# Seven block products for both projections of the attention outputs, in pairs of feature tiles, in banks 4 to 7

**Profiler page.** How to read it: one execution, slowest core, us unless ns; L and a number is a source line. 1 busy time by engine, 2 the same in 40 slices (tenths; PEclk the granted TensorE clock), 3 DMA queues, 4 the chain that set the end, 5 groups by cost and what they waited for, 6 DMA issues and landing times.

```text
span 760.6 us, 14324 instructions
## 1 busy us (share of the span) xinstructions
PE 705.2 (93%) x5335; PEld 458.3 (60%) x5335; DVE 410.1 (54%) x1164; ACT 206.2 (27%) x564; POOL 123.9 (16%) x130
## 2 busy tenths in 40 slices
PE   5999999999988978789998999879999999999996
PEld 2444444645555645466675766547878888886452
DVE  2197899578566757554564564551644343422134
ACT  0401215455233434333333342331100101010111
POOL 0244340140031230311303101230000000000000
PEclk9999999999999999899999999989999999999999
DMA  8999999730679999976674875996210303017011
GB/s 311 414 411 417 421 393 324 303 136 15 231 267 318 311 367 327 339 270 222 227 248 147 306 268 191 319 319 268 101 66 0 111 1 110 1 47 315 28 45 40
DMA packets 60438, 170.27 MB, mean 224 GB/s; under 512 B 7537, under 2 KB 11786, under 8 KB 53586
## 3 DMA queue, kind: packets, MB, share of 16 engines
q1 hardware_dynamic: 50770, 120.97, 44.3%
q0 software_dynamic: 9600, 48.38, 16.3%
HBM read 164.99 MB, written 8.52 MB: 228 GB/s over the span
## 4 chain that ended last, share of the span: by engine, by line
PE 84%; DMA 5%; issue 4%; DVE 3%; SPq 2%; another core or an unknown queue 1%; ACT 1%; DVEq 0%; ACTq 0%
PE bank L799 14%; PE bank L1347 11%; PE bank L1384 7%; PE bank L1392 7%; PE bank L1197 7%; PE bank L1086 4%; PE bank L1181 4%; PE bank L1166 3%; PE bank L1065 3%; PE bank L959 3%; PE bank L1073 3%; PE bank L1133 2%; PE bank L1379 2%; PE bank L1143 2%; DMA ring<-latent 1%
## 5 line engine op out<-in xcount | busy, mean ns | idle before, releaser
L799 PE MATMUL bank<-W,XG 128*128 128x494 f32 x256 | 113.0, 591 | 3.3 <-DMA W<-w_attn 3.3
L660 POOL DMA_INDIRECT KRR<-krT,idxi x64 | 61.6, 962 | 235.2 <-PE bank L1170 220.4
L799 PEld LDWEIGHTS bank<-W,XG 128*128 128x128 f32 x256 | 48.4, 196 | 55.2 <-issue 54.3
L1413 ACT ACTIVATE projP<-bank 128x128 f32<-128x128 f32 (+5 forms) x79 | 30.9, 393 | 120.4 <-PE bank L1347 49.6
L1197 PE MATMUL bank<-W 128*128 128x260 f32 x256 | 60.4, 389 | 0.0
L1413 ACT ACTIVATE W<-bank 128x512 f32<-128x512 f32 (+2 forms) x68 | 39.6, 582 | 70.1 <-PE bank L1133 12.5
L1586 ACT ACTIVATE projP<-bank,projP 128x128 f32<-128x128 f32 (+3 forms) x96 | 49.8, 524 | 29.9 <-DVE projP L2047 29.2
L2328 DVE TENSOR_TENSOR projP<-projP,bank 128x260 f32<-128x260 f32 x49 | 20.3, 425 | 65.2 <-PE bank L1347 65.2
L2047 DVE CUSTOM_DVE_ANT_0 bank<-bank,maskb 128x128 f32<-128x128 f32 (+3 forms) x96 | 45.8, 509 | 14.7 <-PE bank L1065 9.8
L1197 PEld LDWEIGHTS bank<-W 128*128 128x128 f32 x256 | 47.3, 190 | 10.4 <-issue 3.2
L660 POOL DMA_INDIRECT ring<-cmp,idxi x32 | 38.7, 1210 | 74.9 <-DVE VV L1758 52.8
(11 more groups left out here) (388 smaller groups left out, 1098.5 us busy)
## 6 DMA issues: line engine op xcount, KB each, us to landing
ring<-latent SPq DMA_DIRECT2D x200, 256.0 KB
XG<-latent SPq DMA_DIRECT2D x56, 256.0 KB
W<-w_gate SPq DMA_DIRECT2D x12, 1024.0 KB, 4.6
W<-w_attn SPq DMA_DIRECT2D x16, 494.0 KB, 8.8
ring<-w_out SPq DMA_DIRECT2D x2, 2048.0 KB
o_win<-win SPq DMA_DIRECT2D x1, 4088.0 KB
XG<-xT SPq DMA_DIRECT2D x4, 520.0 KB, 8.2
W<-xT SPq DMA_DIRECT2D x1, 2080.0 KB, 13.7
```

The source lines that it names most:

```text
L660: pool.indirect_dma_start(out=dst, out_offset=None, in_=src, in_offset=bass.IndirectOffsetOnAxis(ap=idxi[:, col:col + 1], axis=0)).then_in ...
L799: mm = pe.matmul(bank[2 * (u % 2) + n][:, 0:GW], XG[:, k * TOK + tl * P:k * TOK + (tl + 1) * P], w_part(half, k, n), start=(k == 0), stop= ...
L1413: return act.activation(dst, src, ACT.Copy, scale=scale)
```

**Starting point.**

| | before |
|---|---|
| median of three runs | 760.99 us |
| the profiled execution: its own time, its span | 762.38 us, 760.6 us |
| TensorE matmul, busy | 705.2 us (93%) |
| VectorE, busy | 410.1 us (54%) |
| ScalarE, busy | 206.2 us (27%) |
| mean granted TensorE clock | 0.971 |
| chain of waits: share of TensorE | 84% |
| of that the gate pairs' products (L1347), the projections (L1384), the output tiles (L1392) | 11%, 7%, 7% |

**Task.**

```python
def _merge_out(x, o_a, o_lat, gates, w_kv_up, w_proj_a, w_proj_b, w_out, norm_post):
    ga, gb, ma, mb = gates
    ...
    pa = (o_a * jax.nn.silu(ga)) @ w_proj_a        # 520 x 512 by 512 x 1024
    pb = (o_b * jax.nn.silu(gb)) @ w_proj_b        # 520 x 512 by 512 x 1024
    h = jax.nn.sigmoid(ma) * pa + jax.nn.sigmoid(mb) * pb
    return x + _rmsnorm(h @ w_out, norm_post)      # 520 x 1024 by 1024 x 1024
```

**Change tried.** The projections are computed by the same seven products as the gates, in pairs of feature tiles, with the 512 features of the attention output split in two. `PAIRED` now holds the projection pairs too, and `GATE_PAIRS` those of the gates. Projections use banks 4 to 7, gates and output tiles banks 0 to 3; within a quarter the order is both tiles of `pb`, then both of `pa`. VectorE makes sums of the attention outputs once for each projection, and sums of the weight blocks for each pair. The gate is applied to whole tiles of 520 once the products are added, no longer from the banks by halves.

```diff
         first_product, shared = c_(HALF), c_(HALF)
+        spare = c_(1008)
+        ONE_SUM = 2 * HALF
+        PROJ_IN = {"pb": [W[:, 8256 + i * ONE_SUM:8256 + (i + 1) * ONE_SUM] for i in range(3)] + [spare[:, 0:ONE_SUM]],
+                   "pa": [OF[:, i * ONE_SUM:(i + 1) * ONE_SUM] for i in range(3)] + [VV[:, 0:ONE_SUM]]}
+        PROJ_W = {"pb": [PTd[:, 0:256], PTd[:, 256:512], VV[:, ONE_SUM:ONE_SUM + 256], OF[:, 1560:1816]],
+                  "pa": [Pd[:, 0:256], Pd[:, 256:512], spare[:, ONE_SUM:ONE_SUM + 256], W[:, 8256 + 1560:8256 + 1816]]}
+        pa_t = [QL[:, 0:TOK], projP[:, 7216:7216 + TOK]]
         silu_t = [KRR[:, 512:512 + HALF], OA[:, 2080:2080 + HALF]]
...
             tail += [(kind, c) for kind in ("mb", "ma") for c in (2 * q, 2 * q + 1)]
-            tail += [(kind, c) for c in (2 * q, 2 * q + 1) for kind in ("pb", "pa")]
+            tail += [(kind, c) for kind in ("pb", "pa") for c in (2 * q, 2 * q + 1)]
...
-        PAIRED = [v for v, (kind, x) in enumerate(ztiles) if kind in ("ma", "mb") and x % 2 == 0 and v]
+        PAIRED = [v for v, (kind, x) in enumerate(ztiles) if kind != "wo" and x % 2 == 0 and v]
+        GATE_PAIRS = [v for v in PAIRED if ztiles[v][0] in ("ma", "mb")]
+        OWNER, in_banks = {}, {}
+        for v in range(0, len(ztiles), 2):
+            base = 4 if ztiles[v][0] in ("pa", "pb") else 0
+            OWNER[v], in_banks[base] = in_banks.get(base), v
...
-                for name in ("p1", "c22", "c11", "c12", "c21"):
+                for name in ("p1", "c22", "c11", "c12", "c21") if v in GATE_PAIRS else ("p1",):
...
+        def bank_free(eng, v, n):
+
+            owner = OWNER[v - v % 2]
+            if owner is not None:
+                z_evicted(eng, owner + n // 2, n % 2)
 
...
+        def pair_weights(v):
+
+            kind, x = ztiles[v]
+            if v in GATE_PAIRS:
+                return gate_w[GATE_JOBS.index((kind, x // 2)) % 2].rearrange("p (k m c) -> p k m c", k=KM, m=2)
+            at = (0 if kind == "pa" else 2048) + (x % 4) * P
+            return job(job_of[kind](x))[:, at - at % 2048:at - at % 2048 + 2048].rearrange("p (k t m c) -> p k t m c", k=4, t=2, m=2)[:, :, x % 4 // 2]
+
+        def blocks_of(a):
+
+            k = a.shape[1] // 2
+            return a[:, 0:k, 0], a[:, k:2 * k, 0], a[:, 0:k, 1], a[:, k:2 * k, 1]
+
+        def pair_bank(v, name):
+            return bank[(0 if v in GATE_PAIRS else 4) + PRODUCT_BANK[name]]
+
+        def cell(v, r, n):
+
+            kind, x = ztiles[v]
+            c = slice(n * HALF, (n + 1) * HALF)
+            if kind in ("ma", "mb"):
+                return (tanh_a if kind == "ma" else tanh_b)[r][:, c]
+            return (pa_t[r] if kind == "pa" else h_[x + r])[:, c]
...
-            def gate_pair(v, g):
+            def pair(v, kind):
+
+                gates = v in GATE_PAIRS
+                inner = 4 if gates else 2
+                src = X2 if gates else OA if kind == "pa" else OB
 
                 def stationary(name, kk):
                     if name[0] == "s":
                         return sums_of(v, name)[:, kk * P:(kk + 1) * P]
-                    at = (4 * (int(name[2]) - 1) + kk) * 256 + (int(name[1]) - 1) * P
-                    return gate_w[g % 2][:, at:at + P]
+                    return pair_weights(v)[:, inner * (int(name[2]) - 1) + kk, int(name[1]) - 1]
 
                 def moving(name, kk):
                     if name[0] == "t":
-                        return in_sums(name, kk)
-                    at = (4 * (int(name[1]) - 1) + kk) * TOK + (int(name[2]) - 1) * HALF
-                    return X2[:, at:at + HALF]
+                        return in_sums(name, kk) if gates else PROJ_IN[kind][int(name[1]) - 1][:, kk * HALF:(kk + 1) * HALF]
+                    at = (inner * (int(name[1]) - 1) + kk) * TOK + (int(name[2]) - 1) * HALF
+                    return src[:, at:at + HALF]
 
                 for i, name in enumerate(PRODUCTS):
-                    n = PRODUCT_BANK[name]
                     if i < 4:
-                        z_evicted(pe, v - 2 + n // 2, n % 2)
+                        bank_free(pe, v, PRODUCT_BANK[name])
                     if name == "p6":
-                        pe.wait_ge(S["gate_sums"], PAIRED.index(v) + 1)
+                        if gates:
+                            pe.wait_ge(S["gate_sums"], GATE_PAIRS.index(v) + 1)
+                        else:
+                            pe.wait_ge(S["proj_sums"], 2 * tail[v][1] // 2 + (2 if kind == "pa" else 1))
+                            pe.wait_ge(S["o_sums"], 2 if kind == "pa" else 1)
...
                     a, b = FACTORS[name]
-                    for kk in range(4):
-                        mm = pe.matmul(bank[n][:, 0:HALF], stationary(a, kk), moving(b, kk), start=(kk == 0), stop=(kk == 3))
+                    for kk in range(inner):
+                        mm = pe.matmul(pair_bank(v, name)[:, 0:HALF], stationary(a, kk), moving(b, kk), start=(kk == 0), stop=(kk == inner - 1))
                     mm.then_inc(S["z_ps"], 1)
...
-                    elif kind in ("pa", "pb"):
-                        at, o = (0, OA) if kind == "pa" else (2048, OB)
-                        for k in range(4):
-                            mm = pe.matmul(bk[:, 0:HALF], job(job_of[kind](x))[:, at + k * 512 + (x % 4) * P:at + k * 512 + (x % 4 + 1) * P],
-                                           o[:, k * TOK + hf * HALF:k * TOK + (hf + 1) * HALF], start=(k == 0), stop=(k == 3))
...
-                                pe.wait_ge(S["h"], 2 * (k + 1))
+                                pe.wait_ge(S["h"], k + 1)
...
-                    dst = tanh_a if kind == "ma" else tanh_b
                     act.wait_ge(S["z_ps"], product_at[v, "p1"])
-                    copy(first_product, bank[0][:, 0:HALF]).then_inc(S["z_by_act"], 1)
-                    for name in ("c22", "c11", "c12", "c21"):
+                    if v != PAIRED[0]:
+                        act.wait_ge(S["z_by_dve"], dve_at[v - 2, "c11"])
+                    copy(first_product, pair_bank(v, "p1")[:, 0:HALF]).then_inc(S["z_by_act"], 1)
+                    for name in ("c22", "c11", "c12", "c21") if v in GATE_PAIRS else ():
                         act.wait_ge(S["z_by_dve"], dve_at[v, name])
-                        r, n = int(name[1]) - 1, int(name[2]) - 1
-                        cell = dst[r][:, n * HALF:(n + 1) * HALF]
-                        act.activation(cell, cell, ACT.Tanh, scale=0.5).then_inc(S["z_by_act"], 1)
+                        c = cell(v, int(name[1]) - 1, int(name[2]) - 1)
+                        act.activation(c, c, ACT.Tanh, scale=0.5).then_inc(S["z_by_act"], 1)
...
+            def proj_sums(kind, q):
+
+                v = tile_no[kind, 2 * q]
+                job_landed(dve, job_of[kind](2 * q))
+                if q:
+                    dve.wait_ge(S["z_ps"], product_at[v - 8, "p3"])
+                weight_sums(v).then_inc(S["proj_sums"], 1)
+
+            def output_sums(kind):
+
+                b = (OA if kind == "pa" else OB)[:, 0:4 * TOK].rearrange("p (k n c) -> p k n c", k=4, n=2)
+                b11, b12, b21, b22 = b[:, 0:2, 0], b[:, 0:2, 1], b[:, 2:4, 0], b[:, 2:4, 1]
+                t1, t2, t3, t4 = (x.rearrange("p (k c) -> p k c", c=HALF) for x in PROJ_IN[kind])
+                dve.wait_ge(S["gated"], 2)
+                mark(dve.tensor_tensor(t1, b12, b11, ALU.subtract))
+                settle()
+                mark(dve.tensor_tensor(t2, b22, t1, ALU.subtract))
+                mark(dve.tensor_tensor(t3, b22, b12, ALU.subtract))
+                settle()
+                dve.tensor_tensor(t4, b21, t2, ALU.subtract).then_inc(S["o_sums"], 1)
...
+            def add_p5_p7(v):
+                if ztiles[v][1] >= 2:
+                    dve.wait_ge(S["h"], ztiles[v][1])
...
+            def gate_outputs(v):
+
+                kind, x = ztiles[v]
+                for r in range(2):
+                    dve.wait_ge(S["z_by_act"], act_at[tile_no["ma" if kind == "pa" else "mb", x + r]])
+                    dve.wait_ge(S["z_by_dve"], dve_at[v, "c21" if r else "c12"])
+                    out = pa_t[r] if kind == "pa" else h_[x + r]
+                    gate = (tanh_a if kind == "pa" else tanh_b)[r]
+                    mark(dve.scalar_tensor_tensor(out, gate, 1.0, out, ALU.add, ALU.mult))
+                if kind == "pa":
+                    settle()
+                    for r in range(2):
+                        dve.tensor_tensor(h_[x + r], h_[x + r], pa_t[r], ALU.add).then_inc(S["h"], 1)
 
             merge()
             input_sums()
-            gate_sums(PAIRED[0])
+            gate_sums(0)
             join("parts")
             join("coef")
+            for q in range(4):
+                mb, ma, pb, pa = (tile_no[kind, 2 * q] for kind in ("mb", "ma", "pb", "pa"))
+                if q:
+                    add_p6(mb)
+                    gate_sums(2 * q)
+                    add_p5_p7(mb)
```

(173 more changed lines are left out.)

**After the run.** New time over old: 1.0106, so slower.

The changed kernel took 769.46 us (median, 765.77 to 774.74) against 761.78 us for the kernel before in the same comparison; the ratio is 1.0106, 95% interval 1.0066 to 1.0145. The profiled executions have spans of 769.3 and 760.6 us.

| stretch | before | after | difference |
|---|---|---|---|
| start of the span to the first projection matmul | 565.09 us | 564.61 us | -0.48 us |
| first projection matmul to the last (with three quarters of gate pairs between) | 129.75 us | 125.16 us | -4.59 us |
| idle ahead of the output tiles | 0 | 12.15 us | +12.15 us |
| first output matmul to the end of the span | 65.76 us | 67.38 us | +1.62 us |
| sum | 760.60 us | 769.30 us | +8.70 us |

What follows compares the result with a forecast made beforehand. The prediction took TensorE to bound the stage that changes. From the kernel before, its terms summed as 761.0 - 7.0 + 1.2 + 11.6 + 2.0 = 768.8 us, range 764 to 773.

Steps and rivals of the forecast that it cites:

- Fewer matmuls: In the projections, 28 matmul instructions per pair of tiles replace 32; eight pairs give back 8 x 0.88 = 7.0 us.
- Waits for VectorE in the first quarter: First-quarter sums over the attention outputs follow the last join and the gating; TensorE was expected to wait about 1.2 us.
- The gap: Ahead of the output tiles, TensorE idles about 11.6 us for output weights issued only after the last projection pair.
- The lower clock after the gap: Output tiles start at the lower clock level after TensorE's idling; the way back was put at 2 us, an estimate.
- The strongest way to the other side: First quarter's sums hide and the clock stays up: 761.0 - 7.0 + 11.6 gives 765.6 us, within 1%.

**Why the prediction was right.**

The forecast was 768.8 us with a range of 764 to 773, and slower by over 1% as the likeliest case (0.54, against 0.42 for within 1%); measured were 769.46 us against 761.78 and a ratio of 1.0106, whose interval, 1.0066 to 1.0145, leaves open on which side of 1% it lies. The main cause of the outcome is the one that it named: a wait on a list's last entry, which the diff didn't edit, came to mean another tile when the list grew, and the load of the output weights was issued only when TensorE had no other work left: TensorE stood idle for 12.15 us. With this wait alone put back the changed kernel took 755.95 us against 761.0 (ratio 0.994, 0.9906 to 0.9974), and with this wait alone made late the kernel before, its projections still plain, took 773.62 us (ratio 1.0154, 1.0106 to 1.0201).

- **Fewer matmuls, -7.0 us.** Right as far as TensorE's own time goes: a product of the projections takes 0.88 us, 32 matmul instructions are gone, and TensorE is busy for 698.0 us and no longer 705.2. The stage became 4.6 us shorter; the rest went into the next term.
- **Waits for VectorE in the first quarter, +1.2 us.** This term was too small: they cost about 2.2 us. The waits inside the projections were as thought, 1.3 us: 0.5 for the first sums over the attention outputs, the rest mostly for banks whose adds stand behind the second set of sums. Left out was that the same lag also holds the next gate pair, 0.9 us, since VectorE comes to that pair's weight sums only behind the first quarter's own work. With those weight sums moved ahead of the adds of two products (and the load early), the stretch from the first projection matmul to the last went from 125.2 to 124.2 us.
- **The gap, +11.6 us.** It measured 12.15 us. The load was priced at 11.1 us from its issue, 4.19 MB at the 378 GB/s of the trace of before, and 0.5 us for latency. The packet records show 0.95 us from the issue to the first packet, 10.7 us to the last completion mark of the second block, and 0.5 us more to the matmul: 12.1 us. The mean of 378 GB/s isn't the load's own: the load of `x`, issued 0.85 us behind it, moves bytes in the same stretch, and 4.5 MB had moved when the wait ended after the change, not 4.19. The Trainium skill, in "DMA: Bandwidth & Descriptors", section "Anatomy of one DMA — SWDGE (gpsimd) path", gives a transfer a fixed 2.0 us and 436 GB/s on top, fitted to transfers that GpSimd issues; by that page it is an estimate of 11.6 us for the 4.19 MB taken as one transfer, and this case's trace, with SyncE issuing, shows 12.1.
- **The lower clock after the gap, +2.0 us.** It measured 1.6 us. The granted clock fell to 0.50 in the gap and came back about 3.3 us after the first output matmul started, so that the first output half took 8.55 us and not 6.9. With matmuls that do nothing of use in the gap the clock stayed at 1.00 and the half took 6.94 us, with the load as late as before. The Trainium skill, in "TensorE: Matmul & The Clock Gate", section "HAM oscillation — how this bites in real kernels", says that a wait for a transfer can throttle TensorE so that the next group of matmuls starts cold; the trace agrees, with 0.50 after 12 us of idling.

The terms as measured give -7.0 + 2.2 + 12.15 + 1.6 = +9.0 us; with 0.5 us less ahead of the stage, which is chance, and 0.2 us for where the last product is taken to end, that is the 8.7 us between the profiled spans. The forecast's terms gave +7.8 us, 1.2 less: two terms were too small, by 1.0 and 0.55 us, and one too large by 0.4. That the medians differ by 7.7 us, so close to the forecast, is luck: the interval of the ratio reaches from 5 to 11 us.

The strongest way to the other side, in which the first quarter's sums hide and the clock stays up (765.6 us), failed on both conditions.

**What to carry to other kernels.**

When a change puts new members in a list, look up every place that takes the list's first or last entry, above all in the load queue's program, which such a diff often leaves alone: here it turned a gain of some 5 us (2 to 7; 3.2 by the stages of the trace) into a loss of 8. A load's place in time is worth as much as its length: with 13.8 us of work between its issue and its first use the 4 MB cost nothing, with 12.2 us they cost 1.3, with none 12. Price an idle gap of TensorE with what the clock costs behind it, here 1.6 us after 12 us.

**What the runs showed of the hardware.**

The same load took longer to become usable when it was issued earlier. Issued at the end of the projections, its wait ended 12.1 us after the issue (changed kernel), 12.3 us (kernel before, late load) and 12.15 us (with matmuls in the gap). Issued at the start of the last quarter's projections, it ended 13.6 us after (674.00 to 687.58) and in the other kernel with the early load 13.4 us (680.86 to 694.30). That left a gap of 1.3 us where 0.5 at most was expected. Busy matmuls alone aren't the reason, as the filled gap shows, and neither is a lower rate: 375 GB/s over the 13.6 us, 372 over the 12.1.

The packet records show one share of the load coming late. With the late load the last of the second block's 16 completion marks ends 11.6 to 11.8 us after the issue in each of the three runs. With the early load 15 of the 16 are there after the same time, at 685.61 us and at 692.55, and the sixteenth comes 1.4 and 1.2 us later, at 687.02 and 693.75. The DMA rows from issue to the end of the wait (queue, packets, MB, share of the 16 engines), first with the early load, then the changed kernel's:

```profile
q1 hardware_dynamic: 504, 5.08, 92.5%
q8 instruction: 1, 0.02, 0.5%
q1 hardware_dynamic: 365, 4.51, 91.2%
```

Both runs with the early load have this one packet of instructions, 16 KB, in the stretch, at 682.49 and at 690.44 us, and it takes 1.0 us; none of the three with the late load has one there. In every profiled run such a packet comes between 679 and 691 us, ahead of the late load's issue but amid the early one's transfer. That it made one DMA engine late fits in time and in size; it isn't shown, since no run moved the packet.

In the kernel before, this packet came at 679.05 us, ahead of the issue. The second block's last mark is there at 693.35 us, 12.3 us after the issue and 1.5 us ahead of the first output matmul, which is why the load cost nothing there.
